# The last FFN's tile pairs as two-by-two blocks with seven block products

### Which function is being tuned?

```python
def conv_ffn_2(hn, w_in, conv_w, conv_b, w_out):
    a, u = jnp.split(hn @ w_in, 2, axis=-1)
    a = lax.conv_general_dilated(a, conv_w[:, None, :], window_strides=(1,), padding=[(CONV_W - 1, 0)],
                                 dimension_numbers=('NWC', 'WIO', 'NWC'), feature_group_count=D_FF_2) + conv_b
    return (jax.nn.silu(a) * u) @ w_out
...
h = h + conv_ffn_2(rmsnorm_2(h, norm_ffn_g[layer]), ...)
return rmsnorm_2(h, final_norm_g)
```

### Which lines change?

The first four pairs stay as they were. From the fifth pair on (18 pairs), the two tiles of a pair and the two halves of the contraction make a 2x2 block matrix of weights, and the two halves of the contraction and the two halves of the 512 positions a 2x2 block matrix of inputs. Seven block products replace eight: 4 k-blocks x 3 matmuls of 256 columns each, 84 for a pair. VectorE makes four weight sums for each pair, two pairs ahead, and four input sums once for the FFN; sums are split in high and low parts by ScalarE and GpSimd like weights. Of a pair's four half units three are also used as they are, and split as before. The inputs of the products are scaled by the inverse norm before they are split, so the tiles of these pairs are no longer scaled after them. Intermediate results are copied out of PSUM by ScalarE and added by VectorE.

```diff
+        SUMS = [(H_, H_ + 8 * KB, H_ + 16 * KB, H_ + 24 * KB),
+                (H_ + 4 * KB, H_ + 12 * KB, H_ + 20 * KB, H_ + 28 * KB),
+                (BIG + 16 * KB, BIG + 20 * KB, BIG + 40 * KB, BIG + 44 * KB)]
...
+        class SevenFFN(FFN):
...
+            def product(self, pe, out, hi, lo, rhs, opens):
+                for k in range(4):
+                    c = slice(k * P, k * P + P)
+                    pe.matmul(out, hi[:, c], rhs[0][:, k, :], start=opens and k == 0, stop=False, skip_group_check=True)
+                    pe.matmul(out, hi[:, c], rhs[1][:, k, :], start=False, stop=False, skip_group_check=True)
+                    last = pe.matmul(out, lo[:, c], rhs[0][:, k, :], start=False, stop=k == 3, skip_group_check=True)
+                return last
...
+            def p5(self, pe, a, j):
+                n, q = self.n(a, j), self.slot(a, j)
+                r_u2.wait(pe, n + 1)
+                r_z.wait(pe, n + 1)
+                s_ylo.wait(pe, n + 1)
+                self.product(pe, self.xz(a, j)[0], sy_hi[q][:, 512:1024], sy_lo[q][:, 512:1024], self.t(1), False)\
+                    .then_inc(m_p5.sem, 1)
+            def pe_seven(self, pe, a, j):
+                up, n, q = self.up[a], self.n(a, j), self.slot(a, j)
+                u = up.u0 + 2 * j
+                g, v = u % RING, (u + 1) % RING
+                (x, z), (d, y) = self.xz(a, j), self.gy(a, j)
+                up.pe_start(pe, 2 * j + 1)
+                s_xlo.wait(pe, n + 1)
+                self.product(pe, d, sx_hi[q][:, 0:512], sx_lo[q][:, 0:512], self.t(3), True)
+                up.pe_start(pe, 2 * j)
+                w(pe, split_done, u + 1)
+                self.product(pe, x, whi[:, g, 0:512], wlo[:, g, 0:512], self.b(0), True).then_inc(m_p1.sem, 1)
+                self.product(pe, y, whi[:, g, 512:1024], wlo[:, g, 512:1024], self.b(1), False).then_inc(done, 1)
+                if j > self.first(a):
+                    self.p5(pe, a, j - 1)
+                w(pe, split_done, u + 2)
+                r_copy.wait(pe, n + 1)
+                self.product(pe, d, whi[:, v, 512:1024], wlo[:, v, 512:1024], self.t(4), False).then_inc(done, 1)
+                r_p1.wait(pe, n + 1)
+                self.product(pe, x, sx_hi[q][:, 512:1024], sx_lo[q][:, 512:1024], self.t(2), False).then_inc(m_p6.sem, 1)
+                s_ylo.wait(pe, n + 1)
+                self.product(pe, z, sy_hi[q][:, 0:512], sy_lo[q][:, 0:512], self.b(2), False).then_inc(m_p3.sem, 1)
+            def pe(self, pe):
+                for a in range(2):
+                    up, dn = self.up[a], self.dn[a]
+                    if a == 0:
+                        self.norm.pe_first(pe, [(up, t) for t in range(3)])
+                        for t in range(3, 2 * self.PLAIN):
+                            up.pe_tile(pe, t, rhs_h)
+                        t_lo.wait(pe, 7 * (self.t0 + 1))
+                    for j in range(self.first(a), self.pairs[a]):
+                        self.pe_seven(pe, a, j)
+                    self.p5(pe, a, self.pairs[a] - 1)
+                    for t in range(KD):
+                        dn.pe_tile(pe, t, lambda kt: (st_act_hi[:, kt, :], st_act_lo[:, kt, :]),
+                                   (lambda kt: up.freed(pe, 2 * kt + 1)) if t == 0 else None)
...
+            def act_u2(self, act, a, j):
+                x, z = self.xz(a, j)
+                m_p3.wait(act, self.n(a, j) + 1)
+                act.activation(self.halves(self.value(a, j))[0], x, ACT.Copy).then_inc(r_u2.sem, 1)
+                act.activation(st_tg[:, j % 2, 256:512], z, ACT.Copy).then_inc(r_z.sem, 1)
+            def act_tap(self, act, a, j):
+                i, c = self.index(a, j), j + self.prev[a]
+                act.wait_ge(self.u, 2 * i + 2)
+                act.activation(self.up[a].bank(2 * j)[:], st_tg[:, j % 2, :], ACT.Identity, bias=self.prm_col(c, 3),
+                               scale=self.prm_col(c, 2)).then_inc(self.tap, 1)
...
+            def act_operands(self, act):
+                for n, (src, ready) in enumerate(((st_xs[0][:, :, 0:256], 4), (st_xs[1][:, :, 0:256], 8),
+                                                  (st_xs[1][:, :, 256:512], 8))):
+                    t_xs.wait(act, 8 * self.t0 + ready)
+                    act.activation(st_b_hi[:, n], src, ACT.Copy).then_inc(t_hi.sem, 1)
+                for k, n in enumerate((1, 3, 2, 4)):
+                    t_raw.wait(act, 4 * self.t0 + k + 1)
+                    act.activation(st_t_hi[:, n - 1], st_t[:, n - 1], ACT.Copy).then_inc(t_hi.sem, 1)
+            def act(self, act, down, between=None):
+                self.act_operands(act)
+                up = self.up[0]
+                u = up.u0 + RING
+                for j in range(self.PLAIN - 1):
+                    self.act_tap(act, 0, j)
+                    u = self.highs(u, u + 1)
+                    self.act_gate(act, 0, j)
+                    u = self.highs(u, u + 1)
+                    self.act_out(act, 0, j)
+                    if j == self.PLAIN - 3:
+                        self.act_sx(act, 0, self.PLAIN)
+                        self.act_sy(act, 0, self.PLAIN)
+                for a in range(2):
+                    up, dn = self.up[a], self.dn[a]
+                    if a == 0:
+                        self.act_sx(act, 0, self.PLAIN + 1)
+                    for j in range(self.first(a), self.pairs[a]):
+                        if j > self.first(a):
+                            self.act_u2(act, a, j - 1)
+                        u = self.highs(u, up.u0 + 2 * j + RING)
+                        self.act_p1(act, a, j)
+                        self.act_p7(act, a, j)
+                        if j:
+                            self.act_tap(act, a, j - 1)
+                        if self.following(a, j, 1):
+                            self.act_sy(act, a, j + 1)
+                        if j:
+                            self.act_gate(act, a, j - 1)
+                        if self.following(a, j, 2):
+                            self.act_sx(act, a, j + 2)
+                        if j:
+                            self.act_out(act, a, j - 1)
+                    j = self.pairs[a] - 1
+                    self.act_u2(act, a, j)
+                    self.act_tap(act, a, j)
+                    u = self.highs(u, u + 1)
+                    self.act_gate(act, a, j)
+                    u = self.highs(u, u + 1)
+                    self.act_out(act, a, j)
+                    if a == 0:
+                        nxt = self.up[1].u0
+                        u = self.highs(u, nxt + 2)
+                        self.act_sx(act, 1, 0)
+                        u = self.highs(u, nxt + 3)
+                        self.act_sy(act, 1, 0)
+                        u = self.highs(u, nxt + 4)
+                        self.act_sx(act, 1, 1)
+                    else:
+                        down(act, dn)
+            def pool_seven(self, pool, a, j):
+                n, q, u = self.n(a, j), self.slot(a, j), self.up[a].u0 + 2 * j
+                g, v = u % RING, (u + 1) % RING
+                s_xhi.wait(pool, n + 1)
+                s_four.wait(pool, n + 1)
+                pool.tensor_tensor(sx_lo[q][:], sx[q][:], sx_hi[q][:].bitcast(F32), ALU.subtract).then_inc(s_xlo.sem, 1)
+                pool.wait_ge(hi_done, u + 1)
+                pool.tensor_tensor(wlo[:, g, :], raw[:, g, :], whi[:, g, :].bitcast(F32), ALU.subtract).then_inc(split_done, 1)
+                pool.wait_ge(hi_done, u + 2)
+                s_one.wait(pool, n + 1)
+                pool.tensor_tensor(wlo[:, v, 512:1024], raw[:, v, 512:1024], whi[:, v, 512:1024].bitcast(F32),
+                                   ALU.subtract).then_inc(split_done, 1)
+                s_yhi.wait(pool, n + 1)
+                pool.tensor_tensor(sy_lo[q][:], sy[q][:], sy_hi[q][:].bitcast(F32), ALU.subtract).then_inc(s_ylo.sem, 1)
+            def pool(self, pool, u):
+                lo = [st_b_lo[0][:], st_b_lo[1][:], st_b_lo[2][:], st_t_lo[:, 0], st_t_lo[:, 2], st_t_lo[:, 1], st_t_lo[:, 3]]
+                src = [st_xs[0][:, :, 0:256], st_xs[1][:, :, 0:256], st_xs[1][:, :, 256:512], st_t[:, 0], st_t[:, 2],
+                       st_t[:, 1], st_t[:, 3]]
+                hi = [st_b_hi[:, 0], st_b_hi[:, 1], st_b_hi[:, 2], st_t_hi[:, 0], st_t_hi[:, 2], st_t_hi[:, 1], st_t_hi[:, 3]]
+                def operands(first, end):
+                    for k in range(first, end):
+                        t_hi.wait(pool, 7 * self.t0 + k + 1)
+                        if k >= 3:
+                            t_raw.wait(pool, 4 * self.t0 + (0, 0, 0, 3, 3, 4, 4)[k])
+                        pool.tensor_tensor(lo[k], src[k], hi[k].bitcast(F32), ALU.subtract).then_inc(t_lo.sem, 1)
+                u0 = self.up[0].u0
+                operands(0, 4)
+                self.lows(pool, u, u0 + 7)
+                operands(4, 6)
+                self.lows(pool, u0 + 7, u0 + 8)
+                operands(6, 7)
```

(140 more changed lines are left out.)

118 lines of the change are left out of this document (added).

### Where does the old version spend its time?

How to read it: one execution, slowest core, us unless ns; L and a number is a source line. 1 busy time by engine, 2 the same in 40 slices (tenths; PEclk the granted TensorE clock), 3 DMA queues, 4 the chain that set the end, 5 groups by cost and what they waited for, 6 DMA issues and landing times.

```text
span 2891.2 us, 33386 instructions
## 1 busy us (share of the span) xinstructions
PE 2831.3 (98%) x13263; PEld 2325.7 (80%) x13263; DVE 1305.4 (45%) x1903; ACT 1240.5 (43%) x1771; POOL 1377.2 (48%) x766
## 2 busy tenths in 40 slices
PE   9999999999999999999999999799999999999998
PEld 7877778888888777888888878678888878788887
DVE  6766525522540693552255057734333356342132
ACT  6446535423442774542244244544323345343232
POOL 5435554444445676544444558344444541344443
PEclk9999999999999999999999999899999999999999
DMA  4211223222322222322322342022232322132322
GB/s 147 84 59 55 73 73 107 98 95 95 101 95 95 80 85 87 102 95 95 98 99 95 96 105 84 2 87 95 92 102 96 101 88 56 59 108 86 105 88 87
DMA packets 88889, 256.75 MB, mean 89 GB/s; under 512 B 17440, under 2 KB 22688, under 8 KB 88736
## 3 DMA queue, kind: packets, MB, share of 16 engines
q1 hardware_dynamic: 77600, 252.14, 26.9%
q10 hardware_dynamic: 11136, 2.49, 0.5%
HBM read 248.30 MB, written 2.10 MB: 87 GB/s over the span
## 4 chain that ended last, share of the span: by engine, by line
PE 88%; DVE 6%; ACT 3%; issue 1%; DMA 1%; POOL 0%; SPq 0%; POOLq 0%; DVEq 0%; ACTq 0%
PE bank L412 24%; PE bank L414 24%; PE bank L413 24%; PE bank L444 1%; PE bank L449 1%; PE bank L445 1%; PE bank L968 1%; PE bank L970 1%; PE bank L969 1%; DVE bank L1342 1%; PE bank L1050 1%; ACT h_hi L656 1%; DVE xbr L1649 1%; PE bank L2572 1%; PE bank L2481 0%
## 5 line engine op out<-in xcount | busy, mean ns | idle before, releaser
L2871 POOL TENSOR_TENSOR wlo<-raw,whi 128x1024 fp32r<-128x1024 f32 (+2 forms) x494 | 1126.3, 2282 | 1393.9 <-ACT whi L357 1386.6
L357 ACT ACTIVATE whi<-raw 128x1024 fp32r<-128x1024 f32 (+2 forms) x494 | 496.6, 1006 | 1046.4 <-DMA raw<-in_f_up 482.3
L412 PE MATMUL bank<-h_hi,whi 128*128 128x512 f32 x2208 | 864.4, 391 | 2.1 <-ACT xbc L1177 2.1
L414 PE MATMUL bank<-h_hi,wlo 128*128 128x512 f32 x2208 | 859.3, 389 | 0.0
L413 PE MATMUL bank<-h_lo,whi 128*128 128x512 f32 x2208 | 859.0, 389 | 0.0
L412 PEld LDWEIGHTS bank<-h_hi,whi 128*128 128x128 f32 x2208 | 414.5, 188 | 92.0 <-ACT xbc L1177 3.8
L413 PEld LDWEIGHTS bank<-h_lo,whi 128*128 128x128 f32 x2208 | 414.5, 188 | 87.8 <-issue 2.2
L414 PEld LDWEIGHTS bank<-h_hi,wlo 128*128 128x128 f32 x2208 | 414.4, 188 | 86.4
L412 PE MATMUL bank<-act_hi,whi 128*128 128x512 f32 x864 | 336.2, 389 | 0.9 <-POOL wlo L2871 0.9
L413 PE MATMUL bank<-act_lo,whi 128*128 128x512 f32 x864 | 336.1, 389 | 0.0
L414 PE MATMUL bank<-act_hi,wlo 128*128 128x512 f32 x864 | 336.1, 389 | 0.0
(11 more groups left out here) (516 smaller groups left out, 3602.0 us busy)
## 6 DMA issues: line engine op xcount, KB each, us to landing
raw<-in_f_up SPq DMA_DIRECT2D x216, 512.0 KB, 3.4
raw<-in_f_dn SPq DMA_DIRECT2D x64, 512.0 KB, 3.4
raw<-in_f_dn SPq DMA_DIRECT2D x32, 384.0 KB, 3.0
raw<-in_ssd_xbc SPq DMA_DIRECT2D x22, 512.0 KB, 3.5
raw<-in_lru_in SPq DMA_DIRECT2D x20, 512.0 KB, 3.4
raw<-in_ev_in SPq DMA_DIRECT2D x20, 512.0 KB, 3.6
raw<-in_f_dn SPq DMA_DIRECT2D x32, 320.0 KB, 2.9
raw<-in_ssd_z SPq DMA_DIRECT2D x16, 512.0 KB, 3.4
```

The source lines that it names most:

```text
L357: act.activation(whi[:, s, 0:WIDTH[u]], raw[:, s, 0:WIDTH[u]], ACT.Copy).then_inc(hi_done, 1)
L412: pe.matmul(out, wh, hi, start=kt == 0, stop=False)
L414: last = pe.matmul(out, wl, hi, start=False, stop=kt == n - 1)
L2871: pool.tensor_tensor(wlo[:, s, 0:n], raw[:, s, 0:n], whi[:, s, 0:n].bitcast(F32), ALU.subtract)\
```

### How fast was the old version?

| What | Number |
| --- | --- |
| time, median of three | 2898.08 us |
| span of the profiled execution | 2891.2 us |
| TensorE matmul busy | 2831.3 us, 98% |
| VectorE, ScalarE, GpSimd busy | 1305.4, 1240.5, 1377.2 us (45%, 43%, 48%) |
| chain that ended last: TensorE | 88% of the span |
| VectorE: scaling or product of a 128x512 tile (L802, L815) | 691 ns, 696 ns |
| VectorE: one convolution step (L788, L792) | 755 ns, 754 ns |
| VectorE: low part of the result (L782) | 683 ns |
| VectorE: 128x512 scaled by two factors (L3116) | 741 ns |
| ScalarE: tap (L756), SiLU and rounding of 128x512 (L760, L767) | 783 ns, 579 ns, 579 ns |

### Faster or slower?

The edit cost 1.5% of the run time.

| | before | after |
| --- | --- | --- |
| time, median | 2896.97 us (4 runs, 2895.83 to 2898.35) | 2938.46 us (4 runs, 2937.0 to 2942.6) |
| ratio to before | | 1.0147, 95% interval 1.0133 to 1.0161 |
| span of the profiled execution | 2891.2 us | 2935.3 us |
| TensorE, VectorE, ScalarE, GpSimd busy | 2831.3, 1305.4, 1240.5, 1377.2 us | 2835.4, 1420.3, 1296.7, 1465.5 us |

The kernel is 41.5 us slower; 2895 us was predicted. The page after, its busy times and chain of waits: TensorE's share of the chain fell from 88% to 82%, VectorE's rose from 6% to 9%, and a weight sum now stands among the lines.

A forecast was written before the change was run, and what follows sets the result against it. The prediction took TensorE, 98% of the span busy, to bound the kernel. Pairs -15 us, start +9 and halves' ends +3 summed to -3 us, giving 2895 us, range 2884 to 2909.

The forecast's parts named there:

- The matmul term: Seven-product pairs on TensorE: 84 x 0.118 = 9.9 us against 10.9, about 1.0 us per pair, 18 us over 18.
- The other engines "barely fit": Steady pairs: GpSimd 8.4 us, ScalarE and VectorE about 7 each within 9.9; pair taken as 10.05, gain 15 us.
- The chain of handovers between VectorE and ScalarE: Fifth product to copies before the fourth product two pairs on: about 10.5 us, making some pairs 0.1 to 0.3 longer.
- The way to slower: GpSimd and VectorE slow each other, or the in-order chain takes 12 us: pair 10.8, total 2908 us; slower 0.30.
- The start: Input preparation before the sixth unit's low part, ready near 2553.5 us, wanted at about 2544.6: TensorE waits 9 us.
- The ends of the halves: At each half's end the fifth product waits for ScalarE's copies: 1.5 us twice, 3 us in the sum.
- -15 + 9 + 3 = -3 us: Whole forecast: 15 us gained in the pairs, 9 us lost at the start, 3 us at the halves' ends.

The follow-up runs named there:

- The best version with the real sums: Against the changed kernel, only the second sum tile's low part moved from GpSimd to VectorE, in the change's order: 2922.39 us, ratio 1.0092 to the kernel before.

### Why the prediction of 2895 us was wrong

The main cause: a VectorE instruction with two SBUF operands and a GpSimd instruction block each other for their whole length. The weight sums are such instructions, and GpSimd is subtracting for 8.5 us of each pair; so a pair took 11.63 us, not the 10.08 us that TensorE needs nor the 10.9 us of before. In a steady pair a sum began at 2626.29 us, inside a GpSimd subtraction of 2626.00 to 2628.42, and ended at 2628.96: 0.54 us after it, where such a sum alone takes 0.68. With the sums' second operand read from PSUM, and their width, order and waits as they were, the kernel took 2910.4 us in place of 2938.5: 28 us of the loss. The Trainium skill says in "SBUF — State Buffer", section "Who interferes with whom", that a DVE instruction with two SBUF inputs contends with a GpSimd instruction that reads SBUF, and in its section "SBUF: two separate sides" that whichever of the two starts first has the shared port pair for the whole instruction. The trace agrees, with the 0.54 us above.

- *The matmul term*, a gain of 18 x 1.0 us at most from one eighth fewer columns, was right in kind: 256 columns start every 0.120 us (0.118 was taken), 84 take 10.08 us, and the runs without blocked sums show pairs of exactly that. It is worth 18 x 0.81 = 14.6 us.
- *The other engines "barely fit"*, with pairs of 10.05 us and 15 us gained in all, is the step that failed. Each engine's own time was added up alone (GpSimd 8.4 us: measured 8.5; VectorE 7 us). But 8.5 us of GpSimd and 3.4 us of two-operand VectorE work (four sums and the gate product) exclude each other, 11.9 us in a pair, and the period came out at 11.63. The chain of handovers between VectorE and ScalarE, which I added up to 10.5 us, held the sums at 0.69 us each; in the change they took 5.6 us together, not 2.8. Unblocked, the chain did not bind: the pair was 10.08 us.
- *The way to slower*, 2908 us, named mutual slowing of GpSimd and VectorE, but priced it at 10.8 us a pair. The trace of before already held the price: of VectorE's eight `h_lo` instructions, with two SBUF operands, five took 0.74 us each, like the 741 ns scaling with an operand in PSUM, and the three that met a GpSimd instruction 1.29, 1.78 and 2.88 us.

That row stands in the timeline of the kernel before:

```profile
2515.35 9.11 DVE L660 SCALAR_TENSOR_TENSOR h_lo<-xT,cols,h_hi 128x512 fp32r<-128x512 f32 x8
```

- *The start*, taken as 9 us of waiting for the prepared inputs, cost 17.1: a wait of 13.7 us, and about 3 us because the matmuls then ran at half clock (0.43 us each, the 1.2 GHz level) for five microseconds. The same blocking is in it: VectorE's eight scalings and four sums of the inputs, taken as 11 us, took 16.4, among them one scaling of 2.88 us and two sums of 3.3 us that met GpSimd's subtractions. Without GpSimd's seven input subtractions the wait was 7.4 us and the time 9.5 us shorter, more than half of the start. The rest, VectorE's scaling and sums, is about what the prediction had for the whole. Putting the preparation later gained nothing (2939.7 us); there too the instructions only met others.
- *The ends of the halves*, taken as 3 us, cost more: the last pair's fifth product waited 1.8 us in each half, about as foreseen (1.5), but the second down projection waited another 3.9 us, until ScalarE's SiLU of the last pair was done, and the clock fell after it. With unblocked sums the whole is still 14 us over before: 17 at the start and about 12 around the halves' ends and beginnings, against 14.6 earned.

In the prediction's own terms: it had -15 + 9 + 3 = -3 us. The runs show about -14.6 for the matmuls, +28 for the blocked sums (taken as nothing beyond the 10.05 us), +17 for the start and +12 for the ends, 42 us, and 41.5 were measured.

Two theories of mine fell too. The first was that the blocking hurt only through the chain to the fifth product: taking the sums out of that chain made the kernel 5 us slower (2943.8 us). The second was that demand on the shared access alone sets the pair. With the low part of one of the two weight-sum tiles made by VectorE in place of GpSimd the pair was the demand, 10.67 us against 10.7; with both low parts moved it was not, 11.18 against 9.5. VectorE was busy 98% of the time in both of these, 2.2 us a pair or more of it blocked, so the first agreement does not tell the demand from VectorE's own time. And with both moved and the gate product ahead of the sums the pair was 11.08 us with VectorE busy 90%, which neither explains. What is shown is that the blocking costs the 28 us, not a formula for the pair.

The best version with the real sums took 2922.4 us, still 0.9% over the kernel before. How much of the 12 us at the halves' ends is clock and how much waiting was read from traces only, not tried: with the sums from PSUM the trace has 9.3 us of waits there (1.0 and 0.9 in each half's first pair, 1.8 twice, 3.9) and 2.4 us of half clock.

### What carries over to other kernels?

Before moving work onto VectorE beside a busy GpSimd, add up the GpSimd time and the time of VectorE's instructions with two SBUF operands as if they were one engine; here that sum was 11.9 us where TensorE needed 10.1. It is a warning and not a forecast: where the sum was 9.5 us, pairs still took 11.2. Look in the old trace for a VectorE instruction whose duration swings while its shape doesn't, and give such an instruction a PSUM operand where the data allow it. A saving of one eighth of the matmuls in half-width pieces was 0.81 us in 10.9, so a fixed cost of 17 us at the start outweighs 18 pairs of it.

### What did the runs show of the hardware that I had not expected?

- A 128x512 sum with two SBUF operands took 0.68 to 2.91 us, by whether GpSimd was in an instruction; the same sum with one operand in PSUM took 0.676 to 0.689 us in all 18 cases.
- GpSimd is held up in turn: its 128x1024 subtraction of 2.40 us took up to 3.33 us when it met VectorE's 1.21 us sums.
- The order decides which instruction pays, and a new order did not remove the block: with the gate product ahead of the sums it took 1.84 us in place of 0.69, and the pair grew from 11.63 to 12.15 us.
- In the change TensorE's clock fell to half, for 3 to 7 us, in four more places than the start, each at or just behind a wait of 1.8 to 3.9 us; but behind the same wait of 1.8 us at the first half's end, with the sums from PSUM, it did not fall.
